# RMS norm split in two: weight vector into the matrices, token factor behind the product, with the first slots and the MLP handover rewoven

**Trace summary.** The page is one execution under the profiler, slowest core; times in us unless marked ns, Lnnn a source line. Parts: engine busy times, 40 slices in busy tenths (PEclk is TensorE's granted clock), DMA queues, the critical chain, the costliest instruction groups (busy, mean ns, idle before and its releaser), DMA issues.

```text
span 2610.7 us, 34016 instructions
## 1 busy us (share of the span) xinstructions
PE 2486.2 (95%) x12520; PEld 2080.3 (80%) x12520; DVE 1075.7 (41%) x2591; ACT 739.6 (28%) x1487; POOL 806.7 (31%) x770
## 2 busy tenths in 40 slices
PE   5999999998989999999999799999989999999998
PEld 4787878787968888888887688879978888888886
DVE  7464645454323232323233566662322323232323
ACT  4424343331221212121221355552312121212220
POOL 4223132310333333333332233331133333333331
PEclk9999999998999999999999899998999999999999
DMA  3000000002211111111111200003011111111111
GB/s 115 25 25 25 25 25 25 25 19 80 69 33 49 48 48 48 48 48 48 48 48 43 89 26 25 25 25 103 31 49 49 48 48 48 48 48 48 48 48 65
DMA packets 108200, 120.20 MB, mean 46 GB/s; under 512 B 26048, under 2 KB 94144, under 8 KB 108096
## 3 DMA queue, kind: packets, MB, share of 16 engines
q1 hardware_dynamic: 100720, 103.70, 12.8%
q10 hardware_dynamic: 7376, 15.12, 1.7%
HBM read 110.41 MB, written 8.39 MB: 46 GB/s over the span
## 4 chain that ended last, share of the span: by engine, by line
PE 84%; DVE 8%; POOL 3%; ACT 2%; issue 2%; DMA 0%; POOLq 0%; SPq 0%; ACTq 0%; DVEq 0%
PE gp L350 11%; PE gp L352 10%; PE gp L351 10%; PE sc L350 5%; PE sc L352 4%; PE sc L351 4%; PE tp L351 4%; PE tp L352 4%; PE tp L350 4%; PE o_ps L434 4%; PE sc L400 3%; PE tp L422 2%; PE o_ps L350 2%; PE qt L350 2%; PE qt L351 2%; PE o_ps L352 2%
## 5 line engine op out<-in xcount | busy, mean ns | idle before, releaser
L1209 POOL TENSOR_TENSOR W_lo<-raw,W_hi 128x1024 fp32r<-128x1024 f32 (+2 forms) x200 | 433.7, 2183 | 704.1 <-ACT W_hi L620 704.0
L350 PE MATMUL gp<-W_hi,hT_hi 128*128 128x384 f32 (+1 forms) x1152 | 421.9, 366 | 14.8 <-POOL W_lo L1209 6.7
L352 PE MATMUL gp<-W_hi,hT_lo 128*128 128x384 f32 (+1 forms) x1152 | 384.3, 334 | 0.0
L351 PE MATMUL gp<-W_lo,hT_hi 128*128 128x384 f32 (+1 forms) x1152 | 383.9, 333 | 0.0
L620 ACT ACTIVATE W_hi<-raw 128x1024 fp32r<-128x1024 f32 (+2 forms) x200 | 186.4, 964 | 646.7 <-PE qt L352 559.0
L1148 DVE TENSOR_TENSOR r<-r 128x512 f32<-128x512 f32 x128 | 92.2, 720 | 626.8 <-ACT r L773 626.8
L1295 POOL TENSOR_TENSOR a_lo<-r,a_hi 128x512 fp32r<-128x512 f32 x128 | 166.0, 1298 | 447.5 <-ACT a_hi L775 447.5
L1155 DVE TENSOR_TENSOR X<-tp,X 128x512 f32<-128x512 f32 x256 | 176.8, 692 | 173.8 <-PE tp L352 171.7
L350 PEld LDWEIGHTS gp<-W_hi,hT_hi 128*128 128x128 f32 x1152 | 221.2, 192 | 26.9 <-issue 11.2
L351 PEld LDWEIGHTS gp<-W_lo,hT_hi 128*128 128x128 f32 x1152 | 221.6, 192 | 0.0
L352 PEld LDWEIGHTS gp<-W_hi,hT_lo 128*128 128x128 f32 x1152 | 219.9, 191 | 0.0
(11 more groups left out here) (187 smaller groups left out, 4083.8 us busy)
## 6 DMA issues: line engine op xcount, KB each, us to landing
raw<-in_mlp_w_up SPq DMA_DIRECT2D x64, 512.0 KB, 3.8
raw<-in_mlp_w_down SPq DMA_DIRECT2D x64, 512.0 KB, 3.2
raw<-in_hyb_w_in SPq DMA_DIRECT2D x80, 128.0 KB, 2.5
X<-in_x SPq DMA_DIRECT2D x8, 512.0 KB, 12.0
X<-in_x ACTq DMA_DIRECT2D x8, 512.0 KB, 3.2
raw<-in_swa_w_qkv SPq DMA_DIRECT2D x16, 256.0 KB, 2.7
x_spill<-X ACTq DMA_DIRECT2D x8, 512.0 KB, 2.6
X<-x_spill ACTq DMA_DIRECT2D x8, 512.0 KB, 3.3
```

Of the source, the lines that this page charges most:

```text
L350: mm(o, a[0], b[0], start=first, stop=False)
L351: mm(o, a[0], b[1], start=False, stop=False)
L352: return mm(o, a[1], b[0], start=False, stop=last)
L1209: E.tensor_tensor(W_lo[:, slot, c], raw[:, p % 2, 0:n], W_hi[:, slot, c].bitcast(f32), ALU.subtract).then_inc(w_ready, 1)
```

**Timings so far.**

| what | us |
|---|---|
| time before, median of 3 runs (2612.29 to 2614.32) | 2614.23 |
| the profiled execution, its own time | 2612.44 |
| its span | 2610.7 |
| PE busy (95%) | 2486.2 |
| DVE busy (41%) | 1075.7 |
| POOL busy (31%) | 806.7 |
| ACT busy (28%) | 739.6 |

**Task.**

```python
def rmsnorm(x, g):
    y = x * lax.rsqrt(jnp.mean(x * x, axis=-1, keepdims=True) + EPS)
    return y * g

for layer in range(2):
    h = rmsnorm(x, norm_mix[layer])
    x = x + (even_mixer if layer == 0 else swa_mixer)(h, ...)   # starts with h @ w_in, or h @ w_qkv + b_qkv
    h = rmsnorm(x, norm_mlp[layer])
    x = x + jnp.square(jax.nn.relu(h @ w_up[layer])) @ w_down[layer]
```

**Change tried.** The weight vector of each norm (gcol, a column for each feature block) is multiplied by GpSimd into the raw weight pieces, between load and split, for all projections and up matrices that follow a norm. The tiles of X are transposed as they are. The token factor (nscale) is applied where the product leaves PSUM: as ScalarE's scale for the layer 0 projection, in VectorE's bias addition for layer 1, and, squared, in the addition of the down product. In the head, two tiles are transposed before the first slot and the other six in slots 0 and 1; two pieces of the first matrix are loaded before tiles 1 to 7; squares, decay powers and the end of the masks are placed in the first slots. At the end of an output projection and of the first MLP, tile i - 1 is transposed after tile i's product instead of tile i - 2.

```diff
@@ TensorE
+            def first_T(i):
+                pe.wait_ge(x_full[i], 16)
+                tile_T(X[:, i, :], i, 0, 0)
+            def proj_T(n, i, k):
+                pe.wait_ge(gemm_evac, n + i + 1 + GEMM_BANKS)
+                tile_T(X[:, i, :], i, k, 0)
+            def down_T(m, i, k):
+                pe.wait_ge(d_evac, D_BANKS + m * 16 * NC + 16 * (NC - 1) + 2 * i + 2)
+                tile_T(X[:, i, :], i, k, 1)
...
+            START_T = {(0, 0): 2, (0, 1): 4, (1, 0): 6, (1, 1): 7}
...
-            for i in range(T):
-                norm_T(0, i, 0, 0)
+            first_T(0)
+            first_T(1)
             dr_slots()
...
-                        if j == 2 and i >= 2:
-                            norm_T(m, i - 2, k + T, 0)
+                        if j == 2 and i >= 1:
+                            proj_T(n0 + 2 * T, i - 1, k + T)
...
-                lambda i: norm_T(2, i - 2, 3 * T, 1) if i >= 2 else None)
-            norm_T(2, T - 2, 3 * T, 1)
-            norm_T(2, T - 1, 3 * T, 1)
-            pe.wait_ge(ht_ready, 4 * T)
+                lambda i: down_T(0, i - 1, 3 * T) if i >= 1 else None)
+            pe.wait_ge(ht_ready, 3 * T + T - 2)
             s_slots()
@@ ScalarE
+            def gained_hi(p, slot, width, count, rows=2):
+                act.wait_ge(w_gain, count + p + 1)
+                n = rows * width
+                A(W_hi[:, slot, n * p:n * (p + 1)], raw[:, p % 2, 0:n], ACT.Copy).then_inc(w_hi, 1)
...
-                A(G[:, (t - 1) % RING, :], gp[:, (t - 1) % 2, 0:W], ACT.Copy).then_inc(gemm_evac, 1)
+                i = (t - 1) % T
+                act.wait_ge(rstd_ready, i + 1)
+                A(G[:, (t - 1) % RING, :], gp[:, (t - 1) % 2, 0:W], ACT.Identity,
+                  scale=nscale[:, 0, i:i + 1]).then_inc(gemm_evac, 1)
...
-            for i in range(T + 1):
-                if i < T:
-                    act.wait_ge(x_full[i], 16)
-                    square(0, i)
-                if i >= 1:
-                    copy_T(i - 1, 0, 0)
             for p in range(4):
-                split_hi(p, 0, W, 16 * KQ * (p // 2 + 1))
+                gained_hi(p, 0, W, V_DR)
+                if p < 2:
+                    act.wait_ge(x_full[p], 16)
+                    square(0, p)
+                copy_T(2 + p, 0, 0)
+            square(0, 2)
@@ VectorE
-            def normed(m, i, k):
...
-                E.scalar_tensor_tensor(xn[:, i % 2, :], X[:, i, :], rstd[:, i:i + 1], gain[:, :], ALU.mult,
-                                       ALU.mult).then_inc(xn_ready, 1)
...
-                    E.tensor_tensor(x, d_out[(2 * i + nh) % D_BANKS], x, ALU.add).then_inc(d_evac, 1)
+                    E.scalar_tensor_tensor(x, d_out[(2 * i + nh) % D_BANKS], nscale[:, 1, i:i + 1], x, ALU.mult,
+                                           ALU.add).then_inc(d_evac, 1)
@@ GpSimd
+            def gain_W(p, rows, width, full, m):
+                pool.wait_ge(raw_full[p % 2], full)
+                ...
+                E.tensor_tensor(r, r, gb, ALU.mult).then_inc(w_gain, 1)
...
+                        if t < 2 * T and t % T in GAIN_AT and (g, t // T) != (NG - 1, 1):
+                            p = GAIN_AT[t % T]
...
+                            gain_W(p, 2, W, full, 0)
...
             def mlp(m, first, su, FM):
                 split_two(first + PD0, sd)
                 hidden(m, 0, 0)
+                gain_two(mn, FM + 48)
                 split_two(first + PU1, su)
                 hidden(m, 1, 1)
                 with pool.Fori(0, NC // 2 - 1) as q:
                     for u in range(2):
+                        gain_two(mn, FM + 16 * (4 + 4 * q + 2 * u))
                         split_two(first + 6 + 8 * q + 4 * u, su)
```

More of the change, by code:

```diff
@@ L75, in hybrid_trunk @@
     F_M1 = F_O1 + 32 * (KQ + 2)
+    V_DR = 0
+    V_M0 = NG * 8
+    V_S = V_M0 + 2 * NC
+    V_M1 = V_S + NG * 4
     U_S, A_S = NG * 2 * T, NG * T
@@ L113, in hybrid_trunk @@
         rA, rB = sq[:, 0:2 * HD], sq[:, 2 * HD:4 * HD]
-        st = sb("st", [P, 128])
+        st = sb("st", [P, 144])
+        gcol = sb("gcol", [P, 4, KD])
         neghalf = st[:, 0:8]
@@ L128, in hybrid_trunk @@
         bag = st[:, 98:102]
+        negone = st[:, 102:103]
+        nsum = st[:, 104:120].rearrange("p (m t) -> p m t", m=2)
+        nscale = st[:, 120:136].rearrange("p (m t) -> p m t", m=2)
         A0 = (nc.sbuf_base + 31) // 32 * 32
@@ L140, in hybrid_trunk @@
         G = at("G", [P, RING, W])
+        v0 = off[0]
         V = at("V", [P, T, 2 * HD])
@@ L144, in hybrid_trunk @@
         qT = at("qT", [P, 2, 2 * P])
+        pm0 = off[0]
         Pm = at("Pm", [P, 2, 1024])
         pT = at("pT", [P, 2, 1024])
+        lo0 = off[0]
         rsT = at("rsT", [P, P])
@@ L156, in hybrid_trunk @@
         r2 = at("r2", [P, 2, 512])
-        act1 = off[0]
         a_hi[1], a_lo[1] = at("a_hi1", [P, 2, S], f32r), at("a_lo1", [P, 2, S], f32r)
[L159 to L170, removed]
+        off[0] = lo0
+        tri, dq = at("tri", [P, P]), at("dq", [P, P + 8])
+        junk = at("junk", [P, D])
+        off[0] = pm0
+        di, df, t1 = at("di", [P, T * P], i32), at("df", [P, T * P]), at("t1", [P, T * P])
+        di4 = at("di4", [P, T * P], i32)
+        off[0] -= 4 * T * P
+        t2 = at("t2", [P, T * P])
+        assert off[0] <= lo0
+        off[0] = v0
         NA = HALF_R + HALF_D
@@ L185, in hybrid_trunk @@
         r_out = sc[:, 512:512 + RV]
-        nt_out = [[sc[:, :], tp[:, :]], [sc[:, :], gpf]]
+        nt_out = [[(sc[:, :], tp[:, :])[i % 2] for i in range(T)],
+                  [(sc[:, :], gpf)[i % 2] for i in range(T - 1)] + [tp[:, :]]]
         raw_full = [sem("raw_full0"), sem("raw_full1")]
@@ L191, in hybrid_trunk @@
         w_ready = sem("w_ready")
+        w_gain = sem("w_gain")
         gains_ready = sem("gains_ready")
+        gcol_in = sem("gcol_in")
         x_full = [sem(f"x_full{i}") for i in range(T)]
@@ L200, in hybrid_trunk @@
         act_step, dve_step, pool_step = sem("act_step"), sem("dve_step"), sem("pool_step")
-        ss_ready, rstd_ready, xn_ready, nt_done, ht_hi, ht_ready = [
-            sem(n) for n in ("ss_ready", "rstd_ready", "xn_ready", "nt_done", "ht_hi", "ht_ready")]
+        ss_ready, rstd_ready, nt_done, ht_hi, ht_ready = [
+            sem(n) for n in ("ss_ready", "rstd_ready", "nt_done", "ht_hi", "ht_ready")]
         gemm_done, gemm_evac = sem("gemm_done"), sem("gemm_evac")
@@ L252, in rows, with runs @@
                 return w.rearrange("(d q) n -> q d n", q=P)[:, n * p:n * (p + 1), :]
-            def runs(w, parts, first):
-                for p in range(4):
+            def runs(w, parts, first, pieces=range(4)):
+                for p in pieces:
                     free(first, p)
@@ L260, in runs, with load_D @@
                         sp.dma_start(dst[:, :, c:c + n], rows(w, p, 2)[:, :, bass.ds(start, n)]).then_inc(raw_full[p % 2], 16)
-            def load_D(g, first):
+            def load_D(g, first, pieces=range(4)):
                 c0 = 2 * RH * HD + 2 * RH * RV
-                runs(w_in[0], [(c * 2 * HD, 2 * HD, c0 + c * 8 * HD + g * 2 * HD) for c in range(3)], first)
+                runs(w_in[0], [(c * 2 * HD, 2 * HD, c0 + c * 8 * HD + g * 2 * HD) for c in range(3)], first, pieces)
             def load_R(h, first):
@@ L354, in tile_T @@
             def tile_T(src, i, k, side):
-                b = nt_out[side][i % 2]
+                b = nt_out[side][i]
                 if i >= 2:
@@ L392, in scores @@
                     pe.wait_ge(sm_ready, u0 + n)
-                if kind == "D" and n == 0 and u0 > 0:
-                    pe.wait_ge(r_x, u0 // 2)
+                if kind == "D" and n == 0:
+                    pe.wait_ge(ht_ready, T)
+                    if u0 > 0:
+                        pe.wait_ge(r_x, u0 // 2)
                 if kind == "D":
@@ L484, in dr_slots @@
                         next(steps)
+                        if (s, j) in START_T:
+                            first_T(START_T[s, j])
                         for g, t in now:
@@ L498, in dr_slots @@
                         next(steps)
+                        if s == 0:
+                            first_T(3 + 2 * j)
                         for g, t in now:
@@ L515, in s_slots @@
                         next(steps)
+                        if (t, j) == (0, 0):
+                            down_T(0, T - 1, 3 * T)
                         if 0 <= n < units:
@@ L525, in s_slots, with out_proj @@
                             heads_T("S", t - 1, A_S)
-            def out_proj(n0, slots, first, k, m):
+            def out_proj(n0, slots, first, k):
                 tile_T(X[:, 0, :], 0, k, 0)
@@ L688, in heads_T_copy, with powers @@
                 A(kT[:, c:c + P], qt[:, m * P:(m + 1) * P], ACT.Copy).then_inc(qkt_ready, 1)
+            def powers():
+                for h in range(RH):
+                    A(decay[:, h, :], dq[:, 0:P], ACT.Exp, scale=LG[h])
```

(188 more changed lines are left out.)

60 lines of the change are left out of this document (30 added, 30 removed).

**Forecast.** TensorE was taken to set the pace nearly everywhere. From 2614 us, minus 17 (head), 12 (handover) and 5 (hT_lo), plus 9 (second up matrix) and 1 (GpSimd in slots) gave 2590 us, 8 in 10 between 2574 and 2606.

**Effect.** New time over old: 1.0166, so slower.

The changed kernel takes 2655.0 us (median of 4 runs), the kernel before 2613.3 us beside it: a ratio of 1.0166, with a 95% interval of 1.0154 to 1.0179. It is 42 us slower, where 2590 us was forecast.

What follows compares the result with a forecast made beforehand.

Steps and rivals of the forecast that it cites:

- Head: Start of the kernel: first product near 30 us instead of 51.94, some of the 22 us given back: minus 17 us.
- the 5 us given back: Slots 0 to 5: VectorE still owes masks, angles and low parts, so some of the head's 22 us is lost again.
- Handover from the first MLP to layer 1: Last down product to layer 1: without normalizing, only TensorE's own work remains: minus 12 us.
- The wait for hT_lo at each MLP entry: Entries of the two MLPs: the 2.6 us wait goes at each, minus 5 us together.
- The two products more ahead of the second up matrix: Entries of the two MLPs: GpSimd multiplies two pieces more, about 4.65 us, before W_lo is ready: plus 9 us together.
- Products behind the down products of the other MLP chunks: Elsewhere in the MLPs: the weight products fit behind 20 us of down products, with no term in the sum.
- GpSimd in the attention slots: Attention slots: GpSimd's weight products delay its head factors, 1 us more.
- The way to a slower kernel that the prediction named: Attention slots: 40 products before GpSimd's head factors cost 40 us against 25 gained, 2629 us; slower by over 0.2%: 0.06.

**Why the prediction was wrong.**

The change made the kernel 42 us slower, 2655.0 us against 2613.3, where 2590 was forecast. The main cause, shown: the weight vector is multiplied into the matrices by GpSimd inside the attention slots, and while that product of 1.47 us runs, VectorE's small operations with two SBUF inputs stand still. They lie on the chain from a projected tile to its attention (factor, rotation, transpose), so TensorE waits. With the 40 products of the slots cut to one column the kernel took 2623.3 us against 2655.0, so they cost 31.7 of the 42 us. With each of them replaced by four iotas (instructions of GpSimd that write a row of counting numbers to SBUF and read nothing), which held GpSimd as long, it took 2624.9 us: it is not GpSimd's time that costs, but what its reading does to VectorE. The operation that took 1.60 us beside the product took 0.42 us beside the iotas, and VectorE's busy time, 1100.1 us in the changed kernel, was 1070.8 us with the products cut and 1072.8 us with the iotas. The Trainium skill has this in "SBUF — State Buffer", section "SBUF: two separate sides": the pair of ports that the two engines share is locked for a whole instruction by whichever starts first, and a VectorE operation with two SBUF inputs contends only with a GpSimd operation that reads SBUF. The runs agree with both: the stretched operation ended 0.27 us after the product, and beside iotas, which read nothing, it was not stretched.

Step by step:

- Head, forecast as 17 us less (22 us by an earlier first product, 5 us given back in the first slots): 12.7 us more by the start of slot 8 (111.9 before, 124.6 after). A row was misread: the product at 51.94 us was only the last one in the head's chain, behind the last weight piece; the first product ran at 43.55 us. It did move forward, to 24.0 us, by 19.6 us. The step that failed is the 5 us given back: slots 0 to 7 took 100.6 us in the place of 68.3, so 32.3 us were given back. One part is an order that could be read from the diff: ScalarE copies weight piece, tile, piece, tile; TensorE transposes each tile behind the products of the piece before; so each piece waits for a tile, and each tile for a piece. With the four pieces copied ahead of the tiles, these slots took 8.6 us less (slot 0 fell from 26.4 to 18.3 us) and the kernel 2646.7 us. The weight products in these slots account for another 3.7 us (100.6 against 96.9 with them cut to one column). That makes 12.3 us, from two runs; no kernel had both. The other 20 us no run separates. The trace shows where they can lie: in slots 0 to 7 TensorE was busy for 78.7 us in the place of 63.6, with a mean granted clock of 0.90 in the place of 0.98, and idle for 21.9 us in the place of 4.8. Of the busy time 9.4 us are the 48 transposes of the six tiles, which ran in the head before. The prediction named VectorE's work in these slots and none of TensorE's.

The windows of slots 0 to 7, before and then after (start and end, length, then busy us and count of PE, PEld, DVE, ACT, POOL; clock, DMA share, GB/s):

```profile
43.50:111.90 68.40, 63.63 (x335) 52.23 (x335) 36.24 (x100) 30.73 (x73) 27.85 (x33) 0.98 0.18 47
```

```profile
24.00:124.60 100.60, 78.68 (x382) 64.39 (x383) 47.21 (x111) 46.96 (x110) 43.65 (x55) 0.90 0.12 32
```

- Handover from the first MLP to layer 1, forecast as 12 us less: right. From the start of the last down product to layer 1 it fell from 50.4 to 38.4 us.
- The wait for hT_lo at each MLP entry, forecast as gone (5 us less together): this failed too, the wait stayed, 2.4 us in the place of 2.6 each. Not normalizing takes work from VectorE ahead of it, but the last tile still goes through transpose, high part and low part.
- The two products more ahead of the second up matrix, in each MLP, forecast as 9 us more: the waits there rose from 8.0 us each to 12.1 and 11.7, 7.8 us together, near the forecast. The mechanism holds in part: with the products cut to one column the waits were still 9.8 and 9.4 us, so the products account for 4.6 of the 7.8 us.
- Products behind the down products of the other MLP chunks, forecast as free: right, a down product took 22.3 us before and 22.4 after, an up product 21.8 us in both.
- GpSimd in the attention slots, forecast as 1 us more: this term of the sum failed. It and the head missed by about 30 us each. The 40 products there cost 31.7 us; the stages rose by 21.2 us from slot 8 on in layer 0 and by 10.5 us in layer 1. The way to a slower kernel that the prediction named put 1 us on each of 40 products; they cost 0.79 us each. Its reason, head factors that come late in GpSimd's queue, was wrong: the iotas filled the same queue and cost nothing that can be told from the one-column products (2624.9 against 2623.3 us, with intervals that overlap). Giving this a place in the sum of 1 us was the error. The remainders W_lo already stretched VectorE's operations before the change (a rotation took 1.82 us under a remainder and 0.18 us in other places), and that was there to be read.

Part of the loss comes at TensorE's clock. After the change TensorE was busy for only 3.37 of the 8 us from 64 to 72 us, and for none of the three from 68 to 71. Then it ran 10 us of unbroken work at a mean granted clock of 0.60, with 36 matmuls. From 71 to 79 us the clock was 0.50, the lower of its two levels of 1.2 and 2.4 GHz, and from 81 us on it was 1.00. The same came again at 204 to 222 us:

```profile
64.00:72.00 8.00, 3.37 (x17) 2.54 (x16) 5.88 (x11) 2.66 (x7) 6.38 (x6) 0.86 0.14 35
72.00:82.00 10.00, 10.00 (x36) 8.13 (x35) 4.56 (x14) 4.90 (x14) 6.16 (x8) 0.60 0.13 33
...
204.00:214.00 10.00, 5.70 (x31) 5.13 (x31) 4.36 (x12) 0.42 (x1) 4.13 (x6) 0.96 0.00 0
214.00:222.00 8.00, 8.00 (x30) 6.97 (x30) 3.70 (x10) 3.27 (x10) 5.20 (x5) 0.63 0.04 10
```

Before the change the slot of the second stretch had one too, but a shorter one, 7 us at 0.76:

```profile
189.00:198.00 9.00, 5.84 (x33) 5.11 (x33) 3.30 (x12) 0.44 (x2) 2.71 (x5) 1.00 0.01 2
198.00:205.00 7.00, 7.00 (x32) 5.93 (x31) 3.71 (x10) 3.11 (x10) 3.76 (x4) 0.76 0.00 0
```

At 0.50 the matmuls of 384 columns start 0.32 us apart, at 1.00 they start 0.18 us apart. So a wait of a few microseconds in the slots can be paid a second time behind it. TensorE's busy time for the same 12520 matmuls puts a size on it: 2499.7 us after the change, 2486.2 before, 2491.3 with the slot products cut and 2486.7 with the iotas. By these an estimate for the clock's part is 8 to 14 us; it is inside the costs above, and no run tries the clock alone. The "TensorE: Matmul & The Clock Gate" page of the Trainium skill, section "Part 1: The HAM clock gate", says that half clock, 1.2 of 2.4 GHz, is what the engine gets when it has been idle; the traces agree, with 0.50 granted behind the 3 us without a matmul.

What stays open: the 20 us of slots 0 to 7 above. The 72 products outside the slots cost 7.6 us (2623.3 us with only the slot products cut, 2615.7 with all 112 cut), of which the MLP entries show 4.6. The output projection of layer 1 took 3.9 us more than before in the changed kernel and 0.9 to 4.4 us more in the five others, the most with all products cut, so no cause is given for it. And the kernels that price the products leave the weight vector out, so their numbers in the matrices differ; no run keeps the numbers and moves the product alone.

**What to carry to other kernels.**

Work that is moved to an idle engine is not free if that engine shares its reads with a busy one: look in the trace for operations that take several times their usual time, and for what the other engine does in that moment, before placing long GpSimd operations beside a chain of short VectorE ones. When two sequences are woven on two engines, write down for each piece what it waits for on the other; a ring of such waits costs its full round for each piece. A transfer of work into slots with little slack deserves its own term in the sum, and more so when the same kind of work already shows its price there.

**What the runs showed that was not expected.**

GpSimd's iota of 128 columns took 0.74 us as one of the first operations of the kernel, but 0.24 us in the slots, and one of 256 columns 0.35 us; a duration read in the head does not hold later. VectorE's operations of 0.42 and 0.23 us stretch to the end of GpSimd's whole operation (1.60 and 1.82 us beside 1.47 and 1.83 us); they do not just run slower beside it. The first product after the change, at 24.0 us, is not bound by the product on GpSimd: GpSimd stood idle for 11.3 us until the weight vectors, loaded as columns (gcol), had landed at 19.2 us, and with the products cut to one column the first product still came at 23.8 us.
